# The seven-for-eight scheme a second time inside three projection blocks

## The edit

The three turned blocks go to places 9 to 11. Inside them each of the seven products of a block is again done as seven products of half its size in all directions: 49 products, each a chain of 4 matmuls with 256 moving columns. The inner sums of weights are made by VectorE (four in each phase, of 128 x 512), the inner sums of rows by GpSimd (three in each phase, of 128 x 1024). One of the row blocks is kept as a difference in place of itself while these blocks run, made in the block before and turned back in the last. ScalarE copies two of the seven inner products, VectorE adds up the rest. The rotary stage has one input buffer instead of two, and the stores of the rotated keys are issued by ScalarE in `keep_groups` instead of by GpSimd.

```diff
-    ORDER = [(C_SQ, ACT.Copy), (C_SK, ACT.Copy), (C_MQ, ACT.Copy), (C_SV, ACT.Copy), (C_Q, ACT.Copy), (C_Q + 512, ACT.Copy),
-             (C_K, ACT.Copy), (C_K + 512, ACT.Copy), (C_V, ACT.Copy), (C_V + 512, ACT.Copy), (C_SZ, ACT.Silu),
-             (C_MZ, ACT.Silu), (C_Z, ACT.Silu), (C_Z + 512, ACT.Silu), (C_O, ACT.Sigmoid), (C_O + 512, ACT.Sigmoid)]
+    ORDER = [(C_SQ, ACT.Copy), (C_SK, ACT.Copy), (C_SV, ACT.Copy), (C_K, ACT.Copy), (C_K + 512, ACT.Copy),
+             (C_V, ACT.Copy), (C_V + 512, ACT.Copy), (C_SZ, ACT.Silu), (C_MZ, ACT.Silu),
+             (C_MQ, ACT.Copy), (C_Q, ACT.Copy), (C_Q + 512, ACT.Copy),
+             (C_Z, ACT.Silu), (C_Z + 512, ACT.Silu), (C_O, ACT.Sigmoid), (C_O + 512, ACT.Sigmoid)]
     TURNED = [C_MQ, C_Q, C_Q + 512]
+    DEEP = (9, 10, 11)
     N = len(ORDER)
+    STEPS = {0: ("u2", "u3", "21", "22", "12"),
+             5: ("u2", "11", "a11", "u3", "21", "22", "a21", "+21", "a22", "+22", "12", "a12", "+12")}
...
+        half_of = lambda x: x.rearrange("p (c n) -> p c n", c=4)
+        deep_s21, deep_s4 = half_of(sc23[:, :, :].rearrange("p a n -> p (a n)")), half_of(f1[:, 1024:2048])
+        deep_t3, deep_t2, deep_t4, deep_t1 = (half_of(x) for x in (spare[:, 0:512], kpos[:, :], found[:, :], ss[:, 1536:2048]))
+        deep_five = spare[:, 768:1024]
...
+        a_of = [a11, a12, rows_b, a21, a22, rows_a, rows_d]
+        w_of = ["11", "21", "11", "X", "21", "12", "22"]
+        sub = lambda x, i, j, n: x[:, 4 * i:4 * i + 4, n * j:n * j + n]
+        part_a, part_b, part_c = part2, part3, qout
+        target = [part_a, part_c, part_b, part_b, part_c, part_c, part_b]
+        DEEP_BANK = {"1": 0, "6": 1, "7": 2, "4": 7, "5": 3}
+        deep_at = lambda name: bank[DEEP_BANK[name]][:, 0:256]
...
+                load_next(n, "21")
+                for t in (0, 1, 3, 2):
+                    store_quad(n, 1, t)
+                sp.wait_ge(product, fq.products(n, 6))
+                load_next(n, "12")
+                load_after(n, 2)
+                for kind in (2, 3):
+                    for t in (0, 1, 3, 2):
+                        store_quad(n, kind, t)
...
+            def row_sums(n, phase, which):
+                x, g, done = a_of[phase], fq.deep_phase(n, phase), fq.products(n, phase)
+                if which == 0:
+                    pool.wait_ge(x_split, phase + 1)
+                    if g:
+                        pool.wait_ge(product, done - 2)
+                    nc.gpsimd.tensor_tensor(deep_s21, sub(x, 1, 1, 256), sub(x, 0, 1, 256), ALU.subtract).then_inc(deep_x, 1)
+                elif which == 1:
+                    pool.wait_ge(product, done)
+                    pool.wait_ge(deep_x, 3 * g + 1)
+                    nc.gpsimd.tensor_tensor(deep_s4, sub(x, 1, 0, 256), deep_s21, ALU.subtract).then_inc(deep_x, 1)
+                else:
+                    pool.wait_ge(product, done + 2)
+                    pool.wait_ge(deep_x, 3 * g + 2)
+                    nc.gpsimd.tensor_tensor(deep_s21, deep_s21, sub(x, 0, 0, 256), ALU.add).then_inc(deep_x, 1)
...
-            for n in range(N_TILES):
-                r0, r = rows(n)
-                who, dst = ("prompt", slice(r0, r0 + r)) if n < QT else ("sample", slice(0, NS))
-                pool.wait_ge(sa_done, n + 1)
-                nc.gpsimd.dma_start(outs[f"{who}_k"][dst, :], rqk[0:r, H:2 * H, :].rearrange("p h d -> p (h d)")
-                                    ).then_inc(kq_stored, 16)
-            nc.gpsimd.dma_start(k.sq[:, :], rqk[0:NS, 0:H, :].rearrange("p h d -> p (h d)")).then_inc(kq_stored, 16)
...
+            first, last_ = fq.DEEP[0], fq.DEEP[-1]
+            for phase, x in enumerate(a_of):
+                pool.wait_ge(product, fq.products(first - 1, phase + 1))
+                nc.gpsimd.tensor_tensor(sub(x, 0, 1, 256), sub(x, 0, 0, 256), sub(x, 0, 1, 256), ALU.subtract
+                                        ).then_inc(x_split, 1)
+                if phase == 0:
+                    row_sums(first, 0, 0)
+                    row_sums(first, 0, 1)
+            for n in fq.DEEP:
+                for phase in range(7):
+                    row_sums(n, phase, 2)
+                    if n == last_:
+                        pool.wait_ge(product, fq.products(n, phase) + 4)
+                        x = a_of[phase]
+                        nc.gpsimd.tensor_tensor(sub(x, 0, 1, 256), sub(x, 0, 0, 256), sub(x, 0, 1, 256), ALU.subtract
+                                                ).then_inc(x_split, 1)
+                    if (n, phase) != (last_, 6):
+                        after = (n, phase + 1) if phase < 6 else (n + 1, 0)
+                        row_sums(*after, 0)
+                        row_sums(*after, 1)
...
+                def multiply(g, name, w, x, opens):
+                    for c in range(4):
+                        last = nc.tensor.matmul(deep_at(name), w[:, c, :], x[:, c, :], start=opens and c == 0, stop=c == 3,
+                                                skip_group_check=True)
+                    last.then_inc(product, 1)
+                for phase, (x, name) in enumerate(zip(a_of, w_of)):
+                    g, w = fq.deep_phase(n, phase), at[name]
+                    for q in turned_before(n, phase):
+                        turn_groups(q)
+                    if phase < 2:
+                        loaded(name)
+                    elif phase < 6:
+                        pe.wait_ge(w_sums, 4 * n + {2: 2, 3: 1, 4: 3, 5: 4}[phase])
+                    if g == 0:
+                        pe.wait_ge(sums_read, 20 * fq.plain_before(n))
+                    before = (n, phase - 1) if phase else (n - 1, 6)
+                    read = lambda step: pe.wait_ge(deep_sum, fq.summed_by(*before, step)) if g else None
+                    if phase == 1:
+                        pe.wait_ge(eleven_kept, fq.DEEP.index(n) + 1)
+                    elif g:
+                        read("a11" if phase == 6 else "11")
+                    multiply(g, "1", sub(w, 0, 0, 128), sub(x, 0, 0, 256), True)
+                    pe.wait_ge(deep_x, 3 * g + 1)
+                    pe.wait_ge(deep_w, 4 * g + 2)
+                    read("u2")
+                    multiply(g, "6", deep_t2, deep_s21, True)
+                    pe.wait_ge(u_kept, g + 1)
+                    multiply(g, "1", sub(w, 1, 0, 128), sub(x, 1, 0, 256), False)
+                    pe.wait_ge(x_split, phase + 1)
+                    read("u3")
+                    multiply(g, "7", deep_t3, sub(x, 0, 1, 256), True)
+                    pe.wait_ge(deep_x, 3 * g + 3)
+                    pe.wait_ge(deep_w, 4 * g + 3)
+                    read("12")
+                    multiply(g, "5", deep_t1, deep_s21, True)
+                    pe.wait_ge(deep_w, 4 * g + 4)
+                    read("21")
+                    multiply(g, "4", deep_t4, sub(x, 1, 1, 256), True)
+                    pe.wait_ge(five_kept, g + 1)
+                    multiply(g, "5", sub(w, 1, 1, 128), deep_s4, False)
+                    if phase == 0:
+                        pe.wait_ge(decode_read, n)
+                        for name_ in ("21", "12", "22"):
+                            loaded(name_)
+                        quad_decode(n)
...
+                who, dst = ("prompt", at_) if q < QT else ("sample", slice(0, NS))
+                act.wait_ge(sa_done, q + 1)
+                act.dma_start(outs[f"{who}_k"][dst, :], rqk[0:r, H:2 * H, :].rearrange("p h d -> p (h d)")
+                              ).then_inc(kq_stored, 16)
+                if q == QT:
+                    act.dma_start(k.sq[:, :], rqk[0:NS, 0:H, :].rearrange("p h d -> p (h d)")).then_inc(kq_stored, 16)
...
+            def deep(n):
+                for phase in range(7):
+                    g, done, to = fq.deep_phase(n, phase), fq.products(n, phase), target[phase]
+                    act.wait_ge(product, done + 1)
+                    if phase == 0 and g:
+                        act.wait_ge(deep_sum, fq.summed_by(n - 1, 6, "11"))
+                    if phase == 0 and g == 0:
+                        act.wait_ge(sums_read, 20 * fq.plain_before(n))
+                    if phase in (1, 2):
+                        act.wait_ge(quad_out[0], 64 * n)
+                    if phase == 3:
+                        act.wait_ge(deep_sum, fq.summed_by(n, 2, "u2"))
+                    if phase in (4, 5):
+                        act.wait_ge(quad_out[0], 64 * n + 16 * (phase - 3))
+                    if phase == 6:
+                        act.wait_ge(deep_sum, fq.summed_by(n, 5, "11"))
+                    nc.scalar.activation(to[:, 0, :], deep_at("1"), ACT.Copy).then_inc(u_kept, 1)
+                    if phase == 0:
+                        act.wait_ge(product, done + 3)
+                        act.wait_ge(deep_sum, fq.summed_by(n, 0, "u2"))
+                        nc.scalar.activation(to[:, 0, :], deep_at("1"), ACT.Copy).then_inc(eleven_kept, 1)
+                    act.wait_ge(product, done + 5)
```

(203 more changed lines are left out.)

52 lines of the change are left out of this document (33 added, 19 removed).

## The program it belongs to

```python
def mix_in(x, g_pre, w_in):
    return split_proj(rmsnorm(x, g_pre) @ w_in)        # (1024 + 32) x 2048 by 2048 x IN_W
...
    pp = mix_in(x_p, g_pre, w_in)
    a_p, pC, pn, pm = mlstm_branch(pp, b_gates, g_head, C0, n0, m0, x_p.dtype)   # ml_q, ml_k, ml_v, ml_o, ml_z
    b_p, pk, pv, pki = dsa_prompt(pp, x_p.dtype)       # q, k = rope(sa_q), rope(sa_k); k is an output
    c_p = mem_branch(pp, pmk, pmv, x_p.dtype)          # mem_q
```

## The kernel as it stood

| | |
|---|---|
| time, median of 3 | 2773.22 us (2768.27 to 2780.27) |
| span of the profiled execution | 2768.1 us |
| profiled execution's own time | 2768.27 us, the lowest of the three |
| TensorE matmul busy | 2705.4 us, 98% |
| VectorE busy | 1249.0 us, 45% |
| ScalarE busy | 578.8 us, 21% |
| GpSimd busy | 408.0 us, 15% |

### One profiled run, no edit

One profiled execution on the slowest core, in us unless ns is written; L12 is line 12 of the kernel. 1 busy time (PEld: TensorE's weight loads), 2 busy tenths in 40 slices (PEclk: granted clock), 3 DMA queues, 4 the chain that ended last, 5 costly groups with the idle time before them and its releaser, 6 DMA issues.

```text
span 2768.1 us, 35976 instructions
## 1 busy us (share of the span) xinstructions
PE 2705.4 (98%) x13915; PEld 1921.6 (69%) x13915; DVE 1249.0 (45%) x2149; ACT 578.8 (21%) x1369; POOL 408.0 (15%) x826
## 2 busy tenths in 40 slices
PE   7998999999999999999999999999999999999998
PEld 6674468855854488888888888888755555555553
DVE  3242589867854754232232234453232232345553
ACT  3122458850000000000011100000232222222211
POOL 0000014320000000000000023330113300333431
PEclk9999999999999999999999999999999999999999
DMA  6458312212221312312332344553474411975652
GB/s 226 111 150 259 108 34 75 68 49 71 85 76 62 116 47 64 85 56 76 124 106 70 105 135 141 171 170 122 152 272 136 153 54 41 315 228 170 203 173 83
DMA packets 272709, 341.98 MB, mean 124 GB/s; under 512 B 40892, under 2 KB 225460, under 8 KB 267260
## 3 DMA queue, kind: packets, MB, share of 16 engines
q1 hardware_dynamic: 238940, 262.19, 30.1%
q0 software_dynamic: 16528, 67.92, 7.8%
q10 hardware_dynamic: 17072, 9.58, 1.2%
HBM read 262.16 MB, written 80.01 MB: 124 GB/s over the span
## 4 chain that ended last, share of the span: by engine, by line
PE 87%; DMA 1%; DVE 1%; issue 1%; SPq 0%; ACT 0%; another core or an unknown queue 0%; POOL 0%; DVEq 0%; ACTq 0%; POOLq 0%
PE sbank L1491 45%; PE sbank L1488 10%; PE kept_bank L3304 8%; PE kept_bank L2255 7%; PE sbank L1371 2%; PE kept_bank L2282 1%; PE at_bank_dots L2232 1%; PE mo_bank_dots_num L3269 1%; PE sbank L1256 1%; PE mo_bank_kv L3280 1%; PE sbank L1334 1%; PE mo_bank_kv L3327 1%; PE at_bank_dec L2309 1%; PE kept_bank L3314 1%; PE at_bank_turn L2219 1%
## 5 line engine op out<-in xcount | busy, mean ns | idle before, releaser
L1491 PE MATMUL sbank<-w,xT 128*128 128x256 f32 x3200 | 699.8, 379 | 0.0
L1491 PEld LDWEIGHTS sbank<-w,xT 128*128 128x128 f32 x3200 | 605.9, 190 | 85.0 <-issue 3.3
L1491 PE MATMUL sbank<-w,area 128*128 128x256 f32 x1664 | 361.4, 379 | 0.0
L1971 DVE TENSOR_TENSOR pout_b<-pout_b,sbank 128x256 f32<-128x256 f32 x320 | 134.3, 421 | 500.5 <-PE sbank L1491 411.4
L1491 PEld LDWEIGHTS sbank<-w,area 128*128 128x128 f32 x1664 | 315.8, 190 | 42.8
L1934 DVE TENSOR_TENSOR w<-w 128x2048 f32<-128x2048 f32 x63 | 142.9, 2289 | 318.9 <-PE sbank L1491 255.7
L1586 ACT ACTIVATE pout_b<-sbank 128x256 f32<-128x256 f32 x120 | 45.2, 383 | 892.8 <-PE sbank L1491 648.0
L1491 PE MATMUL sbank<-w 128*128 128x256 f32 x832 | 183.6, 382 | 2.6 <-issue 2.6
L1491 PEld LDWEIGHTS sbank<-w 128*128 128x128 f32 x832 | 159.1, 191 | 24.7 <-issue 2.8
L1488 PE MATMUL sbank<-xT,w 128*128 128x512 f32 x384 | 166.6, 593 | 0.0
L1488 PEld LDWEIGHTS sbank<-xT,w 128*128 128x128 f32 x384 | 72.7, 190 | 90.1 <-issue 90.0
(11 more groups left out here) (483 smaller groups left out, 3440.3 us busy)
## 6 DMA issues: line engine op xcount, KB each, us to landing
w<-in_w_in SPq DMA_DIRECT2D x64, 1024.0 KB
proj<-pout_b SPq DMA_DIRECT2D x208, 128.0 KB, 1.7
area<-in_x_prompt SPq DMA_DIRECT2D x16, 1024.0 KB, 7.4
attention_then_units<-proj SPq DMA_DIRECT2D x128, 128.0 KB, 3.7
area<-roped_q_of_decode POOLq DMA_DIRECT2D x32, 256.0 KB
w<-in_w_out SPq DMA_DIRECT2D x4, 2048.0 KB, 16.6
y_of_groups_b_c<-out_parts SPq DMA_DIRECT2D x32, 256.0 KB
mo_dec_states<-in_state_mlstm_C SPq DMA_DIRECT2D x32, 256.0 KB, 5.7
```

The costliest lines, as they stand in the source:

```text
L1491: last = nc.tensor.matmul(bank[t][:, 0:256], x(c, t * P, (t + 1) * P), at[name][:, c, :], start=first_ and c == 0, stop=c == 7, skip_group ...
L1971: nc.vector.tensor_tensor(out[:, t, :], x[:, t, :], product_at(n, t), ALU.add).then_inc(sums_read, 1)
```

## Expected

TensorE, busy without a gap, was taken to bound the kernel. 34 us saved less 26, 9 and 2 of new waits came to nearly nothing: 2771 us predicted, 2747 to 2793; faster 0.31, same 0.49, slower 0.20.

## Measured

The edit cost 2.0% of the run time.

| | median | ratio to before, 95% interval | span of the profiled execution |
|---|---|---|---|
| before | 2774.08 us (2768.27 to 2780.27) | | 2768.1 us |
| changed | 2828.55 us (2828.03 to 2831.87) | 1.0198 [1.0179, 1.0217] | 2826.4 us |

The changed kernel is slower by 54 us.

What follows compares the result with a forecast made beforehand.

Steps and rivals of the forecast that it cites:

- The 34 us saved on TensorE: Three new blocks: 196 matmuls of 256 columns replace 112 of 512, 85.7 us for 97.2, 11.5 us less per block.
- GpSimd's additions take 2.5 us and fit: Each phase of the new blocks: GpSimd's 128 x 1024 sums take 2.5 us, twice the 512-column row, and fit.
- VectorE's 13 us of work in a phase of 12.25 us find slack: Each phase: VectorE's sums, rotary work and block-wide weight sum take about 13 us; the banks give slack for that.
- The key store waits for ScalarE, eight waits of 3.3 us, 26 us of TensorE's time in all: Rotations wait for ScalarE's late key store; next phase's second product starts near 17.3 instead of 14.0; eight times, 26 us.
- A store behind a 1 MB load holds ScalarE's first copy, 9 us: Sixth phase: ScalarE's first copy waits for a store issued behind the load; TensorE stands about 3 us, 9 in all.
- Entry and exit 2 us: At the borders of the three new blocks: entry and exit cost 2 us more.
- The sum itself: Whole kernel: 34 us saved, less 26 for key-store waits, 9 for sixth-phase waits, 2 for entry and exit: nearly nothing.
- The way named for slower: GpSimd's sums take 3.5 us or more; three in a row hold up a product in all 21 phases; near 2795 us; slower 0.20.

Runs made afterwards that it cites:

- the three repairs: Changed kernel with the key store issued early by SyncE, four stores ahead of the weight load, and entry differences made during block 8: 2787.70 us, ratio 1.0060.

## Review

### Why the prediction was wrong

Forecast was 2771 us, near no change; measured was 2828.55, slower by 2%. The cause is TensorE standing and then running at half clock in the three blocks, and two things of about equal size are behind it. (1) VectorE waits out GpSimd's new 128 x 1024 additions whenever it has to add two SBUF buffers: with these additions cut to a quarter of their width the kernel took 2786.6 us, 42 less. That 42 us holds part of the entry too, where the same additions stand in a row. (2) Three orderings come too late: with the key store issued early, the quadrant stores ahead of the load and the entry's differences spread over the block before, it took 2787.7 us, 41 less. With both it took 2739.8, 89 us less.

The step that failed is that VectorE's sums were priced at what they take alone. With GpSimd's additions narrow and nothing else repaired, which is close to the kernel that the prediction had in mind, the time was 2786.6 us, 16 above the forecast instead of 58.

- **The 34 us saved on TensorE** (196 matmuls of 256 columns for 112 of 512 in a block): right. With nearly all the waits taken away the kernel took 2739.8 us against 2773.0 before, 33 us less.
- **GpSimd's additions take 2.5 us and fit**: this is the step that failed most. Their duration was right (2.35 us where nothing else ran, 2.56 on average), and after the entry they held TensorE up for only 1 us. What they do to VectorE was not in the sum: VectorE's nine sums and four weight sums of a phase were priced at what they take alone, 0.42 and 0.68 us. In the changed kernel they, the rotary products and the block-wide weight sums took 96 us more. The profile of before does not show it in this stretch, as GpSimd was busy for 5 of the 307 us there.
- **VectorE's 13 us of work in a phase of 12.25 us find slack**: right for what they take alone. With the three repairs and GpSimd's additions narrow, TensorE stood for 1.7 of 289.7 us.
- **The key store waits for ScalarE, eight waits of 3.3 us, 26 us of TensorE's time in all**: the mechanism was right. VectorE waited for the store eight times, 46.7 us in all. It is already the next phase's first product that stood for it (4.58 us in the phase shown above), and not the second, as forecast. The size was fair too where GpSimd's additions are narrow: TensorE then waits for VectorE's sums 20.8 us in all. In the changed kernel it was 41.0, as the additions behind the store meet GpSimd's. With the store issued early only 14 us came back, as part of the time won went into waiting for GpSimd (VectorE's lengthening rose from 96 to 122 us). With two causes of one lateness, taking one away leaves the other: the three orderings gave 14, 7 and 12 us one by one and 41 together.
- **A store behind a 1 MB load holds ScalarE's first copy, 9 us**: the mechanism was right. Three waits of TensorE, 6.5 us, went with the stores put first; the time fell by 7 us, at the limit of what the intervals can tell.
- **Entry and exit 2 us**: wrong. GpSimd waits for the end of block 8 in the middle of a loop and then makes six differences of 2.7 us; TensorE's fifth product came 14 us late. Spread over block 8 they gave 12 us back. The diff showed it: the wait stands between the first and the second difference in GpSimd's order. The prediction names GpSimd's work as only the three sums of a phase.
- **Half clock**: not in the sum. 72 us of the stretch ran at 1.2 GHz, which cost 33 us of matmul time. It went with the standing: its cost was 33 us with 60 us of standing, 14 with 37 once the three orderings were repaired, 9 with 33 with narrow additions alone, and none with 3. So the price of standing was about half as much again in the changed kernel, and less where the single waits were short (at most 2.7 us with narrow additions alone).
- **The sum itself**: 34 - 26 - 9 - 2 is 3 us slower, about 2777 us; the forecast of 2771 lies 6 below its own terms.
- **The way named for slower**, GpSimd's sums at 3.5 us or more, did not happen (2.56 us on average). It had the right engine and the wrong path: not the sums' own lateness but VectorE's.

For the block of VectorE, the Trainium skill, "SBUF — State Buffer", section "SBUF: two separate sides", says that VectorE and GpSimd share one pair of ports under an exclusive lock that is held for a whole instruction, and that a VectorE instruction with two SBUF inputs needs it against a GpSimd one that reads SBUF. The trace agrees: a median of 416 ns, and 423 at most, with one input in a matmul bank, up to 2587 ns for the same width with both in SBUF, and all 60 such additions that began while GpSimd added ended at a fixed distance behind it. For the clock, the Trainium skill, "TensorE: Matmul & The Clock Gate", section "HAM oscillation — how this bites in real kernels", counts half of the time at the lower clock as lost; here it was 33 of 72 us, close to half.

What stays open: how the 47 us that the three orderings gave with narrow additions (2786.6 to 2739.8) divide among them was not tried, nor how fast the kernel would be with complete row sums made in another place: the 2739.8 us leave three quarters of them out.

### What to carry to other kernels

Before work is given to an idle GpSimd, list VectorE's instructions in the same stretch that have two SBUF inputs: each one that meets a GpSimd addition must be priced at its own time plus what is left of that addition, here up to 2.2 us more. Follow every engine's order across the border of the changed part, above all waits inside loops. And where TensorE will stand for a few microseconds again and again, add the half clock behind it, here 0.27 to 0.55 us for each us of standing, the more the longer the single waits were.

### What the runs showed of the hardware

- A VectorE addition of 128 x 512 with both inputs in SBUF, 0.68 us alone, takes up to 2.85 us when it begins while GpSimd makes an addition of 2.35 to 2.75 us; it then ends 0.55 us after GpSimd's, in all 35 cases. With an input in a matmul bank nothing is seen (407 to 423 ns over 84 additions).
- The waiting goes both ways: GpSimd's 128 x 1024 addition takes 2.35 us alone, 2.7 to 2.8 us where it begins during a VectorE addition of 512 columns, and up to 4.4 us beside one of 2048 columns.
- TensorE at half clock makes a product of 8 records in 3.2 to 3.8 us instead of 1.9. The granted clock was down after standing of 3.3 us (at 1276), 4.6 (1346) and 2.4 (1367), while the stretch with 1.7 us of standing in 289.7 kept 1.00.
